# A projection's row statistics moved ten conv taps forward in VectorE's program

**Trace summary.** How to read it: one execution, slowest core, us unless ns; L and a number is a source line. 1 busy time by engine, 2 the same in 40 slices (tenths; PEclk the granted TensorE clock), 3 DMA queues, 4 the chain that set the end, 5 groups by cost and what they waited for, 6 DMA issues and landing times.

```text
span 2421.6 us, 32520 instructions
## 1 busy us (share of the span) xinstructions
PE 2288.5 (95%) x12413; PEld 2107.8 (87%) x12413; DVE 1098.1 (45%) x2121; ACT 1006.8 (42%) x1653; POOL 1176.6 (49%) x616
## 2 busy tenths in 40 slices
PE   6998988799579999999999999999999999999998
PEld 6998976355479999999999999999899999999998
DVE  3687798377533245432435432345332344332212
ACT  4554541377334344343334343434343334343432
POOL 3444783135245555555454444444454444555554
PEclk9999998899689999999999999999999999999999
DMA  5544330451144443463333453333363333344443
GB/s 143 142 132 111 102 85 1 45 93 59 44 121 145 122 121 116 119 193 117 101 111 110 119 175 112 100 105 105 97 174 121 109 105 105 105 145 125 135 122 105
DMA packets 542830, 272.12 MB, mean 112 GB/s; under 512 B 107292, under 2 KB 535893, under 8 KB 542165
## 3 DMA queue, kind: packets, MB, share of 16 engines
q1 hardware_dynamic: 542677, 270.06, 39.7%
HBM read 252.65 MB, written 17.43 MB: 112 GB/s over the span
## 4 chain that ended last, share of the span: by engine, by line
PE 71%; DVE 2%; issue 1%; ACT 0%; POOL 0%; SPq 0%; DMA 0%; DVEq 0%; ACTq 0%
PE ffn_bank L138 23%; PE ffn_bank L139 23%; PE ffn_bank L140 23%; PE ffn_bank L2449 1%; PE ffn_bank L2538 1%; PE ffn_bank L2420 1%; DVE ffn_nv L2153 0%; POOL ffn_w_lo L1890 0%; DVE ffn_mt L2099 0%; ACT ffn_w_hi L1900 0%; DVE ffn_mt L2163 0%; DMA ahead_w_raw<-in_w_gate 0%; DVE ffn_xf_lo L2295 0%; PE ffn_bank L2461 0%; DVE ffn_bank L2264 0%
## 5 line engine op out<-in xcount | busy, mean ns | idle before, releaser
L1890 POOL TENSOR_TENSOR ffn_w_lo<-ahead_w_raw,ffn_w_hi 128x1024 fp32r<-128x1024 f32 (+1 forms) x380 | 888.7, 2341 | 914.6 <-ACT ffn_w_hi L1900 914.4
L138 PE MATMUL ffn_bank<-ffn_xf_hi,ffn_w_hi 128*128 128x386 f32 (+5 forms) x1760 | 628.2, 357 | 15.4 <-DVE ffn_xf_lo L2295 11.3
L139 PE MATMUL ffn_bank<-ffn_xf_lo,ffn_w_hi 128*128 128x386 f32 (+5 forms) x1760 | 622.1, 353 | 0.0
L140 PE MATMUL ffn_bank<-ffn_xf_hi,ffn_w_lo 128*128 128x386 f32 (+5 forms) x1760 | 621.2, 353 | 0.0
L1900 ACT ACTIVATE ffn_w_hi<-ahead_w_raw 128x1024 fp32r<-128x1024 f32 (+1 forms) x380 | 391.5, 1033 | 506.1 <-PE ffn_bank L140 310.0
L138 PEld LDWEIGHTS ffn_bank<-ffn_xf_hi,ffn_w_hi 128*128 128x128 f32 x1760 | 331.9, 189 | 31.3 <-issue 16.8
L139 PEld LDWEIGHTS ffn_bank<-ffn_xf_lo,ffn_w_hi 128*128 128x128 f32 x1760 | 333.1, 189 | 12.8 <-issue 0.7
L140 PEld LDWEIGHTS ffn_bank<-ffn_xf_hi,ffn_w_lo 128*128 128x128 f32 x1760 | 332.5, 189 | 12.2
L138 PE MATMUL ffn_bank<-ffn_h_hi,ffn_w_hi 128*128 128x384 f32 (+2 forms) x880 | 312.3, 355 | 3.9 <-DVE ffn_xT L2243 3.6
L139 PE MATMUL ffn_bank<-ffn_h_lo,ffn_w_hi 128*128 128x384 f32 (+2 forms) x880 | 310.9, 353 | 0.0
L140 PE MATMUL ffn_bank<-ffn_h_hi,ffn_w_lo 128*128 128x384 f32 (+2 forms) x880 | 310.0, 352 | 0.0
(11 more groups left out here) (360 smaller groups left out, 3148.5 us busy)
## 6 DMA issues: line engine op xcount, KB each, us to landing
ahead_w_raw<-in_w_gate SPq DMA_DIRECT2D x220, 256.0 KB, 3.3
ahead_w_raw<-in_w_up SPq DMA_DIRECT2D x220, 256.0 KB, 3.3
ahead_w_raw<-in_w_down SPq DMA_DIRECT2D x160, 256.0 KB, 3.2
pin_w_raw<-in_w_in SPq DMA_DIRECT2D x120, 256.0 KB, 3.5
ahead_w_raw<-in_w_out SPq DMA_DIRECT2D x160, 128.0 KB, 2.8
ahead_w_raw<-in_w_down SPq DMA_DIRECT2D x80, 192.0 KB, 2.7
pin_xrow<-in_x_prompt SPq DMA_DIRECT2D x15, 512.0 KB, 5.5
out_y_prompt<-ffn_yrow SPq DMA_DIRECT2D x15, 512.0 KB, 4.6
```

Source lines behind the costliest of these rows:

```text
L138: pe.matmul(out, w_hi, x_hi, start=first, stop=False)
L139: pe.matmul(out, w_hi, x_lo, start=False, stop=False)
L140: return pe.matmul(out, w_lo, x_hi, start=False, stop=last)
L1890: pool.tensor_tensor(w_lo[n % 3][:, 0:c], w_raw[n % 2][:, 0:c], w_hi[n % 3][:, 0:c].bitcast(F32), ALU.subtract).then_inc(s_lo, 1)
```

**Timings so far.**

| | before |
|---|---|
| time, median of 3 (lowest to highest) | 2422.36 us (2422.22 to 2423.01) |
| the profiled execution: time, span | 2423.39 us, 2421.6 us |
| mean granted TensorE clock | 0.975 of full speed |
| TensorE matmul, weight load busy in the span | 95%, 87% |
| VectorE, ScalarE, GpSimd busy in the span | 45%, 42%, 49% |
| TensorE's waits for ScalarE's scaled rows between 30 and 340 us | 9.8 us, 2 times, longest 7.0 |
| TensorE's waits for VectorE's low halves between 30 and 340 us | 2.1 us, once |
| VectorE's waits for the root between 30 and 340 us | 12.9 us, 4 times, longest 6.3 |
| ScalarE's wait for the variances between 30 and 340 us | 9.2 us, once |

**Task.**

```python
def rmsnorm(x, g):
    y = x * lax.rsqrt(jnp.mean(x * x, axis=-1, keepdims=True) + EPS)
    return y * g

z = rmsnorm(x, p['norm_mix']) @ p['w_in']
za, zg, zq, zk, zv, zc = jnp.split(z, SPLITS, axis=-1)
a = za * jax.nn.sigmoid(zg)
a, conv_new = causal_dwconv(a, conv_past, p['conv_a_w'], p['conv_a_b'])   # 31 taps, 256 channels
```

**Change tried.**

`rows_rstd(b + 1)` stands behind the conv taps 0 to 23 of a block in VectorE's program, where it stood behind the taps 0 to 33. The taps 24 to 33 follow it. Nothing else is changed; the taps' order among themselves, `ssm_angles` behind tap 33 and `x_rest` behind tap 53 stay.

```diff
--- before.py
+++ after.py
@@ -432,10 +432,12 @@
                     conv(b, i)
                 if b == 2:
                     ssm_scalars(dve, s5_chain, s5_inputs, H, s_s5act, s_s5ask)
-                for i in range(16, 34):
+                for i in range(16, 24):
                     conv(b, i)
                 if more:
                     rows_rstd(b + 1)
+                for i in range(24, 34):
+                    conv(b, i)
                 if b == 1:
                     ssm_angles(dve, s5_chain, s5_inputs, H, s_s5act, s_s5ask)
                 for i in range(34, 54):
```

**After the run.** Run time went up by 1.1%.

The changed kernel takes 2449.28 us (median of 4, 2447.07 to 2450.96), and the kernel before, run with it, 2422.40 us: a ratio of 1.0110, with a 95% interval of 1.0092 to 1.0127. It is slower by 26.9 us. The forecast was slower, with 2437.5 us. In the profiled executions the spans differ by 25.6 us (2447.2 against 2421.6).

What follows compares the result with a forecast made beforehand. TensorE was taken to set the projection's pace, pausing only for late columns. Losses 4.4 + 5.3 + 5.9 = 15.6 us, less 1.0, are 14.6, plus about 1 us of slow restarts; forecast 2437.5 us, between 2431 and 2442.

Steps and rivals of the forecast that it cites:

- The main cause: Blocks one, two and four: low halves come 5.3, 5.3 and 6.0 us later, losing 15.6 us in all.
- the root alone: Outside the third block: ScalarE gives the root in its own time; earlier variances only lengthen VectorE's idle, 6.30 us in the fourth.
- The third block: There TensorE's 7.04 us wait for scaled rows falls to about 1, but the fifth transpose gains only about 1 us.
- The restart of TensorE: First matmuls behind new TensorE idle may run slower, about 1 us in all, an estimate.
- The second block: Low halves come 5.3 us later; TensorE's fifth transpose already waits 2.05 us for them, so 5.3 us is lost.
- The rival that the prediction named: Later low halves hide in misread slack, only the 7.04 us wait shrinks: 2416.5 us; chance of faster 0.04.

**Why the prediction was right about the way and wrong about the size.**

**The main cause, as forecast: ten taps came to stand between the reciprocals and the low halves.** The kernel became 26.9 us slower (2449.28 us against 2422.40), where 15.1 had been forecast. The prediction said that in the first, the second and the fourth block VectorE gains nothing by coming earlier, because ScalarE reaches the root in its own time, and that the ten taps which then stand behind the reciprocals delay the next block's low halves, for which TensorE waits. The traces show it: TensorE's waits for the low halves grew from 2.1 to 29.4 us, while those for the scaled rows fell only from 9.8 to 3.5. With the low halves and the angles moved ten taps forward as well, so that twenty taps stand between as before, the kernel took 0.9982 (0.9973 to 0.9992) of the time of the kernel before, where the change alone took 1.0110; with the angles moved too but not the low halves it took 1.0101 (1.0086 to 1.0116). So what costs is the ten taps between the reciprocals and the low halves, not the early variances.

One detail the prediction had otherwise: it named the root alone as what VectorE waits for. In the first and the second block the time of the ten taps went into the wait ahead of the variances, for ScalarE's squares (from 4.88 to 11.03 us and from 1.91 to 7.17), so there not even the variances came earlier. In the fourth block 2.4 us went into that wait, 2.6 into the wait for the root (from 6.30 to 8.91), and 1.3 into the variances themselves, which took 1.50 us instead of 0.17.

**The third block, as forecast: almost nothing.** The prediction gave it a gain of 1 us up to the fifth transpose of the next block's rows, the first that needs a low half, since VectorE works there nearly without a pause and its low halves come hardly earlier. It was 0.9 us in the changed kernel and 1.2 with this block's part alone. With that part alone the kernel's time was unchanged (ratio 1.0004, 0.9995 to 1.0014), though a wait of 7.0 us for the scaled rows had shrunk to 0.9: the wait moved to the low halves.

**Where the sum failed.** The table cuts each block in two: from the gating of its second value tile, just ahead of VectorE's taps, to TensorE's fifth transpose of the next block's rows, and from there to the next gating.

| block | up to the fifth transpose: forecast | measured | behind it: measured |
|---|---|---|---|
| first | +4.4 us | +4.8 us | +2.2 us |
| second | +5.3 | +8.9 | +0.6 |
| third | -1.0 | -0.9 | +2.2 |
| fourth | +5.9 | +6.3 | +2.1 |
| sum | +14.6 | +19.1 | +7.1 (forecast about 1) |

Two terms were mis-sized.

*The restart of TensorE (the slow stretch right behind a wait), forecast with about 1 us, measured 7.1.* Behind each new wait of 5.5 to 10.9 us the turns and the first products ran at a granted clock of 0.50, the lower of its two levels (1.2 GHz instead of 2.4): 16 transposes took 3.67 us instead of 1.91, and matmuls after them were slower too. The prediction had read just this from one row of the kernel before (3.68 us after 7.04 us of idle) and then charged about 1 us for all the boundaries together. It also overlooked that the third block swaps one wait for another behind which the restart is as slow. Filling the waits with transposes whose results are not used kept the clock at 1.00 in the first and the fourth block and brought back 1.8 and 2.0 of the 2.2 and 2.1 us there. In the second and the third block the filling left waits of about 2 us and the clock fell again (0.64 and 0.56), so for their 0.6 and 2.2 us the clock is read from the changed kernel's rows and not shown by a run. The Trainium skill's page "TensorE: Matmul & The Clock Gate", in "What's actually happening", says that the lower clock is the default and that activity releases it; this trace agrees, by the 0.50 behind the waits and the 1.00 behind the filling in the first and the fourth block.

*The second block, forecast with 5.3 us, measured 8.9.* The prediction counted the taps alone. But the angles (`ssm_angles`) stay behind tap 33 and so came to run ten taps after the reciprocals, no longer mostly in a gap between GpSimd's subtractions but during two of them: two of three small instructions took 2.3 and 2.4 us instead of 0.17, the three 4.92 instead of 0.57, and all of the angles 6.6 instead of 3.0. With the angles put back ahead of the ten taps, the stretch was 5.2 us longer than before, which is the forecast, and TensorE's wait for the low halves fell from 10.9 to 7.3 us. The Trainium skill's page "SBUF — State Buffer", in "Who interferes with whom", says that a VectorE instruction with two inputs in SBUF contends with a GpSimd instruction that reads SBUF, and in "Summary: rules for kernel authors" that the second one to issue is blocked until the first finishes; the 2.3 and 2.4 us agree, as GpSimd's subtraction lasts 2.4.

Together these make 6.1 + 3.6 us beyond the forecast; with 0.4 each for the first and the fourth block and 0.1 for the third they bring the terms of the prediction, 14.6 + 1.0 = 15.6 us (the forecast took 15.1), to the 26.1 that the stretches add up to, within 0.1. The 0.4 and 0.4 lie in the reciprocals, which came 0.5 us later behind the gating than before in the first and in the fourth block (28.2 us against 27.7, 27.8 against 27.4); the first figure was 29.1 in another run, so it scatters. The rival that the prediction named, 2416.5 us because the later low halves hide in slack, fell: TensorE waited 29.4 us for them.

**What to carry to other kernels.**

Before a statistic is moved forward on one engine, look at what the engine that answers it does: if it gets there no sooner, the move only pushes work behind the reply, and everything that stands behind both moves back; keep the number of instructions between the reply and its consumer. A wait of several microseconds that is new on TensorE should be charged with its restart at every place where it arises: here 2.1 to 2.2 us at each of three boundaries. And where small instructions with two SBUF inputs go, look at what GpSimd does at that moment: here three of them took 4.92 us instead of 0.57.

**What the runs showed of the hardware.**

Even VectorE's instruction for the variances, 4 elements wide and with one SBUF input, was held while GpSimd worked. In the changed kernel it took 0.16 us in the third block, when GpSimd was idle, and 1.44 us in the second block, where it ends at 135.09 and GpSimd's subtraction at 135.06 us. This cost nothing there, since ScalarE came to the root later still. The page "SBUF — State Buffer" of the Trainium skill counts tensor_scalar, in "Who interferes with whom", among the operations that can take the ports shared with GpSimd when their operands meet certain conditions; the two rows agree.

```profile
133.65 1.44 DVE L375 TENSOR_SCALAR pin_var<-pin_ss 128x4 f32<-128x4 f32 x1 [7.17 <-ACT pin_square L284]
```

```profile
132.66 2.40 POOL L262 TENSOR_TENSOR pin_w_lo<-pin_w_raw,pin_w_hi 128x1024 fp32r<-128x1024 f32 x1 [2.12 <-ACT pin_w_hi L276]
```

Waits of middling length on TensorE were followed by either clock: behind 2.37 us of idle 16 transposes took 1.97 us in the changed kernel, behind 2.76 us they took 3.43 us in the kernel before, at the same turn of the first block. Behind 2.53 us at that turn they took 3.34 us with only the third block's variances moved (granted clock 0.54), and 1.97 with the low halves moved too (1.00). What decides between them, these runs don't settle.
